# Attention scores from two rounded products over stacked query parts, with the row sums applied behind the value product

### What is the reference?

```python
qa = rms_norm(qa.reshape(B, S, N_Q_HEADS, HEAD_DIM), lw['q_norm'])
ka = rms_norm(ka.reshape(B, S, N_KV_HEADS, HEAD_DIM), lw['k_norm'])
va = va.reshape(B, S, N_KV_HEADS, HEAD_DIM)
if rope_a is not None:
    qa = apply_rope(qa, *rope_a)
    ka = apply_rope(ka, *rope_a)
...
s = jnp.einsum('bqhgd,bkhd->bhgqk', qi, k, preferred_element_type=jnp.float32) * scale
p = jax.nn.softmax(s, axis=-1).astype(v.dtype)
return jnp.einsum('bhgqk,bkhd->bqhgd', p, v)
```

### What was edited?

Query and key are no longer held as one fp32 value each after the turn. ScalarE writes the rounded high part from PSUM, and VectorE writes what is left as a rounded low part. The high and low parts of a query head are stacked on the 128 partitions (64 and 64), and the keys' high parts and low parts are each written twice, on both halves of the partitions, so that two rounded products over 128 rows give the whole score. The turns of q and k move ahead, in between the tiles of `kr` and `vr`, with four PSUM banks in turn. The probabilities are turned without being scaled; the sums of a pair are inverted at once, spread over the output by two small products with the identity into the same PSUM bank, and VectorE instead of ScalarE takes the output out of PSUM and multiplies it. The decay masks of the retention are made earlier, and the value columns have an array of their own.

```diff
-QK_TURNS = ((0,), (1, 2), (3,), (4, 5))
+QK_TURNS = {3: 0, 4: 1, 5: 2, 6: 3, 7: 4, 8: 5}
...
                 def turn_qk(tt):
-                    if tt >= 2:
-                        w(pe, qt_a, l, tt - 1)
                     if tt < NT:
                         w(pe, qk_v, l, tt + 1)
...
+                    for part in range(2) if tt < NT else (1,):
+                        n = qk_item(tt, part)
+                        if n >= 4:
+                            w(pe, ql_v, l, n - 3)
+                        src = kc_raw if tt == NT else zq[:, tt, 512 * part:512 + P * part]
+                        for j in range(src.shape[1] // P):
+                            i = pe.transpose(ps[:, n % 4, j * P:(j + 1) * P], src[:, j * P:(j + 1) * P], ident)
+                        i.then_inc(qt_p.sem, 1)
...
-                    part = slice(a * DH, a * DH + DH)
-                    if tt < NS:
-                        pe.matmul(bank(b), qT[part, i4, tok(tt)], kT[part, 0:512], start=True, stop=True)
-                        i = pe.matmul(bank(b + 1, P), qT[part, i4, tok(tt)], kT[part, 512:640], start=True, stop=True)
-                    else:
-                        i = pe.matmul(bank(b, P), qT[part, i4, tok(tt)], kT[part, 640:768], start=True, stop=True)
+                    both = qs[tt][:, (2 * i4 + a) * P:(2 * i4 + a + 1) * P]
+                    for m, kk in enumerate((k_high, k_low)):
+                        if tt < NS:
+                            mm(bank(b), both, kk[:, a, 0:512], m, 2)
+                            i = mm(bank(b + 1, P), both, kk[:, a, 512:640], m, 2)
+                        else:
+                            i = mm(bank(b, P), both, kk[:, a, 640:768], m, 2)
                     i.then_inc(s_p.sem, 1)
 
                 def turn_probs(u):
-                    w(pe, nm_v, l, u + 1)
+                    w(pe, e_a, l, u + 1)
...
+                    i.then_inc(pv_p.sem, 1)
+                    w(pe, rc_v, l, v + 1)
+                    for a in range(2):
+                        sums = recip[:, 2 * v + a:2 * v + a + 1].broadcast_to([P, DH])
+                        i = pe.matmul(ps[a * DH:(a + 1) * DH, 6 + v % 2, P:2 * P], sums, ident, start=True, stop=True)
+                    i.then_inc(pv_p.sem, 1)
...
-                w(pe, qt_a, l, NT + 1)
+                w(pe, ql_v, l, NQK)
                 score(0)
                 project_split(2, "vr", NT - 1)
                 score(1)
...
+                def high_qk(tt):
+
+                    for part in range(2) if tt < NT else (1,):
+                        n = qk_item(tt, part)
+                        w(act, qt_p, l, n + 1)
+                        for a in range(2):
+                            if part == 0:
+                                i = A(q_half(tt, a, a), heads(ps[rows_of(a), n % 4, :]), ACT.Copy, scale=float(DH) ** -0.5)
+                            else:
+                                for to in (a, 1 - a):
+                                    i = A(k_high[rows_of(to), a, keys_of(tt)], ps[rows_of(a), n % 4, 0:P], ACT.Copy)
+                        i.then_inc(qt_a.sem, 1)
...
+                def low_qk(tt):
+
+                    for part in range(2) if tt < NT else (1,):
+                        n = qk_item(tt, part)
+                        w(V, qt_a, l, n + 1)
+                        for a in range(2):
+                            if part == 0:
+                                i = STT(out=q_half(tt, a, 1 - a), in0=heads(ps[rows_of(a), n % 4, :]),
+                                        scalar=float(DH) ** -0.5, in1=q_half(tt, a, a).bitcast(F32), op0=ALU.mult,
+                                        op1=ALU.subtract)
+                            else:
+                                for to in (a, 1 - a):
+                                    i = TT(out=k_low[rows_of(to), a, keys_of(tt)], in0=ps[rows_of(a), n % 4, 0:P],
+                                           in1=k_high[rows_of(a), a, keys_of(tt)].bitcast(F32), op=ALU.subtract)
+                        i.then_inc(ql_v.sem, 1)
+
                 for tt in range(NT):
                     if tt == 3:
                         split_z("vr")
+                        low_qk(0)
+                    if tt == 4:
+                        low_qk(1)
...
                 for tt in range(NS):
+                    low_qk(tt + 2)
                     w(V, z_a, l, 3 * NT + tt + 1)
...
-                def norm_probs(u):
-                    n = 640 if u // HQ < NS else P
-                    w(V, e_a, l, u + 1)
-                    step.do(V.reciprocal(recip[:, u:u + 1], psums[:, u:u + 1]))
-                    TS(out=prob[u % 2][:, 0:n], in0=prob[u % 2][:, 0:n], scalar1=recip[:, u:u + 1], scalar2=None,
-                       op0=ALU.mult).then_inc(nm_v.sem, 1)
+                def invert_sums(v):
+
+                    w(V, e_a, l, 2 * v + 2)
+                    V.reciprocal(recip[:, 2 * v:2 * v + 2], psums[:, 2 * v:2 * v + 2]).then_inc(rc_v.sem, 1)
+
+                def take_att(v):
+
+                    w(V, pv_p, l, 2 * v + 2)
+                    if v % 4 == 0:
+                        w(V, hr_g, l, 2 * (v // 4) + 2)
+                    step.do(V.tensor_copy(recip_t, ps[:, 6 + v % 2, P:2 * P]))
+                    TT(out=attT[:, v % 4, tok(v // 4)], in0=ps[:, 6 + v % 2, 0:P], in1=recip_t, op=ALU.mult
+                       ).then_inc(at_v.sem, 1)
...
```

More of the change, by code:

```diff
@@ L144, in trunk @@
         const = sb("const", PERSISTENT.shape[1])
-        small = sb("small", 3900)
+        small = sb("small", 4156)
         slots_u = sb("slots_u", BLK_IDX + 2, U32)
@@ L166, in trunk @@
         b_low = [rounded(f"branch{b}_low", after_h + 4 * T * b, 4 * T) for b in range(3)]
+        at_q = 4 * SLOT
+        qs = [rounded(f"q_stacked{t}", at_q + 7680 + 1024 * t + (1536 if t >= 2 else 0), 1024) for t in range(NT)]
+        k_high = rounded("k_high", at_q + 9728, 1536).rearrange("p (a c) -> p a c", a=2)
+        k_low = rounded("k_low", after_h + 4 * T, 1536).rearrange("p (a c) -> p a c", a=2)
         o_high = [rounded("o_high0", at_small + 4 * T, 512), rounded("o_high1", 4 * SLOT + 17152, 512)]
@@ L218, in trunk @@
         v_cache = take(small, P)
-        assert at[0] <= 3900, at[0]
+        kc_raw = take(small, P)
+        recip_t = take(small, P)
+        assert at[0] <= 4156, at[0]
         xr = w_(0, NT * D).rearrange("p (t d) -> p t d", t=NT)
@@ L228, in trunk @@
         norm_rows = aux[0:8, 1280:1408]
-        kc_raw = aux[:, 1408:1536]
         s_raw = aux[:, 1536:2560]
@@ L244, in trunk @@
         cond_in = sem("cond_in")
-        bias_in = [sem(f"bias{g}_in") for g in range(3)]
+        bias_in = [sem("first_bias_in"), sem("later_biases_in")]
         waited = sem("waited")
@@ L311, in trunk @@
         rr_v = signal("ret_roped", NS)
-        qt_p = signal("qk_turned", 6)
-        qt_a = signal("qkT_ready", 6)
+        NQK = 2 * NT + 1
+        qt_p = signal("qk_turned", NQK)
+        qt_a = signal("qk_high", NQK)
+        ql_v = signal("qk_low", NQK)
         s_p = signal("scores", 40)
@@ L317, in trunk @@
         pt_p = signal("probs_turned", 40)
-        nm_v = signal("probs_normed", 40)
+        rc_v = signal("row_sums_inverted", 20)
         pt_a = signal("probsT_ready", 40)
         pv_p = signal("pv_done", 40)
-        at_a = signal("attT_ready", 20)
+        at_v = signal("attT_ready", 20)
         kd_g = signal("kdec_ready", 8)
@@ L552, in trunk @@
         zr = w_(0, NT * 3 * 512).rearrange("p (t i c) -> p t i c", t=NT, i=3)
-        qT = w_(7680, 4 * T).rearrange("p (i t) -> p i t", i=4)
-        kT = w_(10240, 768)
-        zq = w_(11264, NT * 768).rearrange("p (t c) -> p t c", t=NT)
+        zq = w_(11264, NT * 640).rearrange("p (t c) -> p t c", t=NT)
+        vv = w_(14464, NT * P).rearrange("p (t c) -> p t c", t=NT)
         prob = [w_(15104 + 640 * a, 640) for a in range(2)]
@@ L653, in in_halves, with qk_item, rows_of, q_half @@
             return a.rearrange("p (s c) -> p s c", s=2)
+        def qk_item(tt, part):
+            return 2 * tt + part if tt < NT else 2 * NT
+        def rows_of(a):
+            return slice(a * DH, (a + 1) * DH)
+        def q_half(tt, a, to):
+            return qs[tt].rearrange("p (i a t) -> p i a t", i=4, a=2)[rows_of(to), :, a, :]
+        def keys_of(tt):
+            k0 = tt * P if tt < NS else (640 if tt == PROMPT else 512)
+            return slice(k0, k0 + P)
         def cond_of(tt):
@@ L667, in mod_group @@
             def mod_group(l, g, b):
-                pe.wait_ge(bias_in[g], 16 * (l + 1))
+                pe.wait_ge(bias_in[min(g, 1)], (16 if g == 0 else 32) * (l + 1))
                 for k in range(KD):
@@ L756, in turn_qk @@
                 def turn_qk(tt):
-                    if tt >= 2:
-                        w(pe, qt_a, l, tt - 1)
                     if tt < NT:
                         w(pe, qk_v, l, tt + 1)
[L762 to L765, removed]
-                w(pe, aux_in, l, aux_in.per)
```

(105 more changed lines are left out.)

### What did one profiled run look like?

How to read it: one execution, slowest core, us unless ns; L and a number is a source line. 1 busy time by engine, 2 the same in 40 slices (tenths; PEclk the granted TensorE clock), 3 DMA queues, 4 the chain that set the end, 5 groups by cost and what they waited for, 6 DMA issues and landing times.

```text
span 2323.6 us, 26584 instructions
## 1 busy us (share of the span) xinstructions
PE 2118.3 (91%) x10879; PEld 1633.4 (70%) x10879; DVE 1314.4 (57%) x1740; ACT 802.4 (35%) x1018; POOL 262.0 (11%) x212
## 2 busy tenths in 40 slices
PE   4999999999999969999669999999999995899991
PEld 1686556599996558888537755657999844788881
DVE  1495345534443468888556743463444244788893
ACT  2214421210001138778432254111000011687871
POOL 2142010200000111000111401101000000100102
PEclk9999989999999869999879999999999996899996
DMA  9124520211314379999631244021212313799984
GB/s 369 46 111 163 232 68 1 107 39 73 110 55 181 106 287 409 410 413 403 236 140 64 107 187 154 10 73 37 84 62 91 122 77 138 293 415 410 416 330 154
DMA packets 95099, 417.13 MB, mean 180 GB/s; under 512 B 7496, under 2 KB 9592, under 8 KB 64128
## 3 DMA queue, kind: packets, MB, share of 16 engines
q1 hardware_dynamic: 70656, 329.27, 36.7%
q0 software_dynamic: 19536, 68.25, 7.8%
q10 hardware_dynamic: 4784, 17.87, 1.9%
HBM read 378.85 MB, written 36.50 MB: 179 GB/s over the span
## 4 chain that ended last, share of the span: by engine, by line
PE 89%; DVE 5%; DMA 3%; ACT 1%; issue 1%; POOL 0%; PEldq 0%; ACTq 0%; DVEq 0%; POOLq 0%
PE ps L665 76%; PE ps L789 3%; PE ps L801 2%; PE ps L677 2%; DMA ring_lo<-in_w_in_dram 1%; PE ps L1096 1%; PE ps L862 1%; PE ps L1107 1%; PE ps L790 1%; DMA work<-y_dram,slots_u 1%; DVE work L2018 1%; DVE work L2020 1%; DVE work L2021 1%; DMA const<-in_persistent_dram 0%; PE ps L870 0%
## 5 line engine op out<-in xcount | busy, mean ns | idle before, releaser
L1975 DVE TENSOR_TENSOR expert_low<-ring_lo,expert_high 128x2048 fp32r<-128x2048 f32 x172 | 386.3, 2285 | 3.4 <-ACT expert_high L1459 3.4
L1459 ACT ACTIVATE expert_high<-ring_lo 128x2048 fp32r<-128x2048 f32 x172 | 326.3, 1914 | 108.4 <-PE ps L665 91.4
L665 PE MATMUL ps<-ring_lo,hT 128*128 128x512 f32 (+1 forms) x800 | 322.2, 559 | 23.9 <-ACT hT L1263 12.6
L665 PEld LDWEIGHTS ps<-ring_lo,hT 128*128 128x128 f32 x800 | 152.0, 194 | 172.6 <-issue 167.7
L665 PE MATMUL ps<-expert_high,x_high 128*128 128x512 f32 x512 | 208.0, 406 | 9.6 <-DVE expert_low L1975 9.6
L665 PE MATMUL ps<-expert_high,x_low 128*128 128x512 f32 x512 | 202.6, 396 | 0.0
L665 PE MATMUL ps<-expert_low,x_high 128*128 128x512 f32 x512 | 201.2, 393 | 0.0
L1408 ACT ACTIVATE work<-ps 128x640 f32<-128x640 f32 x48 | 33.8, 705 | 448.8 <-PE ps L665 448.8
L665 PE MATMUL ps<-h_hi,w_hi 128*128 128x320 f32 x768 | 175.1, 309 | 2.7 <-POOL h_lo L2145 2.7
L665 PE MATMUL ps<-h_lo,w_hi 128*128 128x320 f32 x768 | 175.0, 309 | 0.0
L665 PE MATMUL ps<-h_hi,slot_rounded 128*128 128x320 f32 x768 | 174.9, 309 | 0.0
(11 more groups left out here) (285 smaller groups left out, 3626.2 us busy)
## 6 DMA issues: line engine op xcount, KB each, us to landing
ring_lo<-in_w_up_dram SPq DMA_DIRECT2D x64, 1024.0 KB, 8.1
ring_lo<-in_w_gate_dram SPq DMA_DIRECT2D x54, 1024.0 KB, 8.1
ring_lo<-in_w_down_dram SPq DMA_DIRECT2D x54, 1024.0 KB, 8.3
ring_lo<-in_w_in_dram SPq DMA_DIRECT2D x26, 2048.0 KB, 7.9
ring_lo<-in_w_mod_dram SPq DMA_DIRECT2D x24, 2048.0 KB, 11.4
y_dram<-branch ACTq DMA_DIRECT2D x32, 512.0 KB, 8.2
work<-in_w_down_dram SPq DMA_DIRECT2D x10, 1024.0 KB, 8.6
work<-in_w_gate_dram SPq DMA_DIRECT2D x10, 1024.0 KB, 8.4
```

Source lines behind the costliest of these rows:

```text
L665: return pe.matmul(out, lhsT, rhs, start=(k == 0), stop=(k == n - 1))
L1459: A(e_high[n % HIGH], e_raw[n % RAW], ACT.Copy).then_inc(ec_a.sem, 1)
L1975: TT(out=e_low[n % RAW], in0=e_raw[n % RAW], in1=e_high[n % HIGH].bitcast(F32), op=ALU.subtract).then_inc(el_v.sem, 1)
```

### How fast was the old version?

| | before |
|---|---|
| median of 3 runs (lowest to highest) | 2325.22 us (2318.07 to 2326.08) |
| span of the profiled execution | 2323.6 us |
| TensorE matmul busy | 2118.3 us (91%) |
| VectorE busy | 1314.4 us (57%) |
| ScalarE busy | 802.4 us (35%) |
| GpSimd busy | 262.0 us (11%) |
| chain that ended last, share of TensorE | 89% |

### What was expected?

The prediction took TensorE to bound the sample tiles' attention. From 2325 us it took 19 for shorter pairs, added 8 lost ahead of the attention, and with a little less in the prompt tile came to 2313.5 us, range 2301 to 2326.

### What happened to the run time?

Faster: a run takes 0.63% less time than it did.

| | before | after |
|---|---|---|
| median (lowest to highest) | 2322.52 us (2318.07 to 2326.08), 4 runs | 2308.01 us (2307.25 to 2310.96), 4 runs |
| ratio, 95% interval | | 0.9937, 0.992 to 0.9955 |
| span of the profiled execution | 2323.6 us | 2306.7 us |
| TensorE matmul busy | 2118.3 us | 2084.2 us |
| VectorE busy | 1314.4 us | 1302.8 us |

The median before is over one run more than the one ahead of the prediction. The change takes 0.63% off the time, about 14.5 us.

The account below looks back on a forecast made before the run.

Parts of the forecast that it names:

- TensorE bounds the attention: In the sample tiles' attention TensorE sets the pace, one pair of heads taking 5.18 us; VectorE and ScalarE wait for it.
- A rounded score at 0.73 to 0.85 us: In the sample tiles' attention, a score as four rounded products costs 0.73 to 0.85 us instead of 1.27.
- The forecast's way to a slower kernel: Narrow products four times slower, low parts colliding with GpSimd: gain 8 us, front costs 20, 2337 us; slower by over 0.5%: 0.14.
- A pair of 4.6 us instead of 5.18: Sample tiles: shorter scores plus 0.25 us of products with inverted sums give 4.45 us, about 4.6 with copies and exponentials just in time.
- 32 pairs give 19 us: Sample tiles' attention: 0.58 us less per pair, in 32 pairs of both layers, takes off 19 us.
- 8 us lost ahead of the attention: Before the attention, VectorE's low parts delay the first score: 4 us lost a layer, 8 in all.
- ten passes: Before the attention, VectorE's ten passes for each tile come to about 2.5 us, 13 us a layer.
- Dropping the scaling saves little: In the attention, dropping VectorE's scaling saves little, since it was covered; no size given.
- A little less again in the prompt tile: In the prompt tile the time falls a little further, taking the sum to 2313.5 us.

### Why was the prediction right, and where its sizes were off?

The prediction forecast 2313.5 us, 11.7 us under the time of before, by a shorter pair of heads less some loss ahead of the attention. Measured were 2308.0 us, 14.5 us under the median before. That the time came out so near to the forecast is in part luck, as the last point below shows. The main cause of the gain is that a score of one head against 640 keys, two fp32 products over 64 rows, became four rounded products over 128 rows: TensorE spends 0.76 us on it instead of 1.27 us. With the rounded scores alone the kernel took 2308.5 us, the same as with the whole change; with the unscaled probabilities alone it took 2320.8 us, against 2322.4 us before. The moved turns and masks were not undone by themselves; the stretch ahead of the attention, where they stand, became longer and not shorter.

- **TensorE bounds the attention.** Right for the kernel before, in part for the changed one. TensorE's busy time in the sample tiles of layer 1 fell by 12.3 us (97.4 to 85.1) and the stretch by only 7.5 us (100.1 to 92.6), so TensorE stands idle for 7.5 us of it instead of 2.8. VectorE's 36 and ScalarE's 52 busy us (before 47 and 55) are far below the stretch; it is single copies of ScalarE that TensorE now waits for.
- **A rounded score at 0.73 to 0.85 us.** Right. High and low part start 0.38 us apart, 0.76 us for a score. With 0.227 us for the 512 columns, 0.15 us are left for the 128 rounded columns, inside the estimate of 0.14 to 0.20 us. Two such narrow products by themselves, in the prompt tile of the changed kernel, start 0.17 us apart:

```profile
283.13 0.33 PE L687 MATMUL ps<-k_high,q_stacked 128*128 128x128 f32 x1
283.30 0.28 PE L687 MATMUL ps<-k_low,q_stacked 128*128 128x128 f32 x1
```

The forecast's way to a slower kernel began with narrow products that run four times slower, 0.23 us for 128 columns; they take less than that. In the kernel before, the 512 columns of a score in fp32 lie between these two starts:

```profile
214.07 1.12 PE L789 MATMUL ps<-work 64*128 64x512 f32 x2
...
215.03 0.38 PE L790 MATMUL ps<-work 64*128 64x128 f32 x2
```

The Trainium skill, "FP8 and Floating Point Precision", TensorE Precision Notes, says that true fp32 goes through the array in four passes; the trace agrees, with 0.96 us for 512 fp32 columns (214.07 to 215.03 us before) against 0.227 us for a rounded product.
- **A pair of 4.6 us instead of 5.18.** Right: 4.65 us. Two scores give back 1.02 us, the two products that spread the inverted sums cost about 0.22 us (issued twice, they made the pair 4.86 us), and about 0.25 us is a new wait: with the short score, ScalarE's copy of one head's turned probabilities is no longer covered when the next turn wants its bank.
- **32 pairs give 19 us.** Too much. At equal clock a layer's sample tiles gave 7.5 us, 15 us for both. The product of pairs and gain left out the two groups of modulation products (the conditioning, two columns, times the layer's modulation weights) that stand in each layer's attention. Behind each, TensorE now waits about 1.25 us for ScalarE, which must first empty the four modulation rows:

The changed kernel's timeline behind the first of these groups:

```profile
238.36 1.04 PE L705 MATMUL ps<-branch,const 1*2 1x512 f32 x8
...
239.47 2.42 ACT L1273 ACTIVATE branch<-ps 2x512 f32<-2x512 f32 x4 [6.50 <-PE ps L705]
...
241.91 0.70 ACT L1369 ACTIVATE work<-ps 128x640 f32<-128x640 f32 x1
...
242.67 1.09 PE L687 MATMUL ps<-work 128*64 128x128 f32 x16 [1.25 <-ACT work L1369]
```

Before, two fp32 scores and a turn hid most of it. The waits of TensorE for ScalarE's copies in that stretch of layer 0 (in total, times, longest):

```profile
PE ps L828 <- ACT work L1369: 3.7, 13, 0.7
PE ps L687 <- ACT work L1369: 3.5, 4, 1.3
```

They come to 7.2 us a layer; in layer 1 of the kernel before, at full clock, the matching two were 0.5 and 0.8 us. From the first to the last values, 15 pairs on, layer 1 became 6.0 us shorter (94.3 to 88.3) and not 15 x 0.53 = 8.0; the 2.0 us between are about what the two new waits cost. The other 1.5 us of the gain came ahead of the first values, where two scores are shorter and the first turn no longer waits for the scaling.

- **8 us lost ahead of the attention.** Right in kind, too large. VectorE does work without a pause into the first row maximum, its low parts take 2.6 us a tile, in six passes, where the forecast had ten passes and 2.5 us, and TensorE waits 2.3 us for the last of them. But the rotations around them are done while TensorE is still in the last projections, and two scores, each 0.5 us shorter, lie ahead of the second maximum. Counted from the first turn of the layer's tokens it came 0.7 and 0.9 us later, 1.6 us for both layers. Counted from the layer's very first turn it is 0.7 and 1.9 us, but the 1.0 us between lie ahead of the work that the change moves or adds.
- **Dropping the scaling saves little.** Right, and in layer 1, at full clock, it saves nothing. It is shown from both sides: without it and with fp32 scores 0.9988 of the time before, and putting it back beside rounded scores leaves the time where it was. Beside rounded scores the scaling costs in layer 0, at its start, about what leaving out the spreading products saves later: the sample tiles take 92.8 us with it and 92.6 without. In layer 1, at full clock, they take 91.86 us with the scaling and 92.62 without, so this part of the change costs 0.8 us there, and 2.1 us beside fp32 scores.
- **"A little less again in the prompt tile".** Wrong and small: from the last sample values to the first state product the stretch grew by 0.9 us in layer 0 and 0.1 us in layer 1. The clocks differ there (0.95 before and 0.89 after in layer 0, 0.91 and 1.00 in layer 1), so its size at equal clock stays open.
- **What the sum did not have.** The traced executions before and after differ by 16.9 us (2323.6 and 2306.7). The terms above give 15 - 1.6 - 1.0 = 12.4 us, close to the 11.7 us that were forecast. Another 5.7 us are the 14 us of half clock in layer 0's attention of the kernel before, which the trace after does not have; stages that are the same in both kernels differ by up to 2 us each way and take back 1.2 us in all. So the forecast's terms came out together by luck, a gain too large (19 us for 15) against a loss too large (8 us for 1.6), and the measured time lies lower by the clock. That the change as such removes this fall of the clock is not shown: both traces of the kernel before have it at that place, and the four traces of the changed kernel, of each part of the change alone and of the changed kernel with doubled spreading products do not, but nothing here says why.

### What carries over to other kernels?

Where a matrix product in fp32 has only half the rows of the array in use, high and low rounded parts of one operand can be stacked on the rows: two rounded passes then replace an fp32 product, and the price is the splitting on other engines, to be placed where those are idle. When the bounding engine gets faster inside a ring of engines, look for the buffer that its longer work used to cover: here one bank for turned probabilities takes 0.25 us of each pair's gain back. Judge such a change by the same stretch at the same granted clock, since whole times carry falls of the clock that a reader cannot put down to it: here one of 14 us cost 5.7 us.

### What did the runs show of the hardware that was not expected?

In both traces of the kernel before, TensorE's granted clock fell from 2.4 to 1.2 GHz soon after 284 us and came back before 300 us (0.57 of full over 284 to 300 us), although the records show the engine busy for 8.00 of the 8 us ahead, most of it in products with two output rows. Behind the same instructions in layer 1 it did not fall (1.00 over 1419 to 1435 us), nor in layer 0 of the changed kernel, of each part of the change alone and of the changed kernel with doubled spreading products (1.00 over 268 to 300 us). The Trainium skill, "TensorE: Matmul & The Clock Gate", What's actually happening, says that the gate follows how busy the array has been of late; a busy share of 100% ahead of the fall does not bear that out in the sense of the profile's busy time.

The same program, unedited, measured 1.0011 of itself (1.0001 to 1.0022) when its executions were taken as a kernel of their own: a tenth of a per cent between two sets of executions needs no change of the kernel.
